# A trunk on eight cores: weight tensors in HBM in groups of 64 loads, rows of a load 512 KB apart

**Trace summary.** How to read it: one execution, slowest core, us unless ns; L and a number is a source line. 1 busy time by engine, 2 the same in 40 slices (tenths; PEclk the granted TensorE clock), 3 DMA queues, 4 the chain that set the end, 5 groups by cost and what they waited for, 6 DMA issues and landing times.

```text
span 916.4 us, 11597 instructions; the slowest of 8 cores (913.0 to 916.4 us)
## 1 busy us (share of the span) xinstructions
PE 762.5 (83%) x4605; PEld 624.1 (68%) x4605; DVE 535.5 (58%) x1123; ACT 264.9 (29%) x435; POOL 0.2 (0%) x4
## 2 busy tenths in 40 slices
PE   4089998799899879998799897999899955677765
PEld 2089998699899869998588675887699511222331
DVE  0946555423589976543799888989679732410000
ACT  1120010000201034210787767877511130030100
POOL 0000000000000000000000000000000000000000
PEclk9579999999999989999999999999999988989999
DMA  9999999999999999999999999999999999999997
GB/s 269 334 338 336 330 329 336 339 339 331 331 343 333 327 334 339 333 331 328 337 340 334 330 338 340 327 336 339 338 326 338 338 343 328 335 328 342 338 332 244
DMA packets 42251, 303.11 MB, mean 331 GB/s; under 512 B 4691, under 2 KB 5076, under 8 KB 5590
## 3 DMA queue, kind: packets, MB, share of 16 engines
q1 hardware_dynamic: 41760, 301.22, 97.5%
q10 hardware_dynamic: 438, 1.16, 0.4%
HBM read 302.10 MB, written 0.26 MB: 330 GB/s over the span
## 4 chain that ended last, share of the span: by engine, by line
DMA 49%; PE 30%; DVE 15%; ACT 3%; issue 2%; SPq 0%; ACTq 0%; DVEq 0%
DMA ring<-stream_in 45%; PE bank L608 16%; DVE ada_buf L1370 5%; PE bank L716 4%; PE bank L718 4%; PE bank L717 4%; DVE ring_lo L1415 3%; DMA small<-small_in 2%; DVE conv_out L1603 2%; DVE odd_taps L1603 2%; DMA ada_buf<-ada_in 1%; ACT w_hi L1088 1%; SPq L571 0%; PE bank L688 0%; PE bank L747 0%
## 5 line engine op out<-in xcount | busy, mean ns | idle before, releaser
L608 PE MATMUL bank<-h,ring 128*128 128x128 f32 (+3 forms) x2176 | 307.7, 302 | 40.0 <-ACT h L1106 29.0
L608 PEld LDWEIGHTS bank<-h,ring 128*128 128x128 f32 x2176 | 300.6, 196 | 48.5 <-ACT h L1106 26.5
L1370 DVE SCALAR_TENSOR_TENSOR ada_buf<-ada_buf,cond 128x1024 f32<-128x1024 f32 x144 | 170.9, 1219 | 21.0 <-DMA ada_buf<-ada_in 21.0
L1415 DVE TENSOR_TENSOR ring_lo<-ring,w_hi 128x1024 fp32r<-128x1024 f32 x132 | 155.1, 1221 | 18.7 <-ACT w_hi L1088 18.0
L1088 ACT ACTIVATE w_hi<-ring 128x1024 fp32r<-128x1024 f32 x132 | 135.8, 1062 | 55.3 <-DMA ring<-stream_in 28.8
L626 PE MATMUL bank<-ring,h 128*64 128x512 f32 (+2 forms) x384 | 76.8, 536 | 40.9 <-DMA ring<-stream_in 38.4
L716 PE MATMUL bank<-w_hi,h_hi 128*128 128x512 f32 x192 | 74.5, 388 | 13.0 <-DVE h_lo L1404 7.0
L626 PEld LDWEIGHTS bank<-ring,h 128*64 128x64 f32 x384 | 25.9, 142 | 87.0 <-DMA ring<-stream_in 53.5
L718 PE MATMUL bank<-ring_lo,h_hi 128*128 128x512 f32 x192 | 73.4, 382 | 0.0
L717 PE MATMUL bank<-w_hi,h_lo 128*128 128x512 f32 x192 | 73.1, 381 | 0.0
L608 PE MATMUL bank<-first_act,ring 128*128 128x192 f32 x352 | 59.7, 333 | 3.5 <-DMA ring<-stream_in 3.4
(11 more groups left out here) (204 smaller groups left out, 670.8 us busy)
## 6 DMA issues: line engine op xcount, KB each, us to landing
ring<-stream_in SPq DMA_DIRECT2D x214, 1024.0 KB, 30.2
ada_buf<-ada_in SPq DMA_DIRECT2D x72, 1024.0 KB, 29.4
ring<-stream_in SPq DMA_DIRECT2D x2, 512.0 KB, 8.2
x<-x_in ACTq DMA_DIRECT2D x1, 768.0 KB, 13.2
small<-small_in ACTq DMA_DIRECT2D x1, 290.5 KB, 19.8
out_x<-end_x SPq DMA_DIRECT2D x2, 128.0 KB, 1.7
mats<-ident_in ACTq DMA_DIRECT2D x1, 64.0 KB, 16.1
cond<-c_in ACTq DMA_DIRECT2D x1, 4.0 KB
```

What stands on the lines that cost most here:

```text
L608: mm = nc.tensor.matmul(out, ring[slot_at(b)][:, i, :], rhs, start=start, stop=stop)
L1370: V.scalar_tensor_tensor(w, w, 1.0, cond[:], ALU.mult, ALU.mult, accum_out=mods[:, i:i + 1]).then_inc(mod_cols.sem, 1)
L1415: V.tensor_tensor(ring_lo[slot_at(b)][:, i:i + HALF_BLOCK, :], ring[slot_at(b)][:, i:i + HALF_BLOCK, :], w_hi[g % HI_BUFS][:].bitcast(F32) ...
```

**Old kernel.**

| | before |
|---|---|
| time, median of 3 runs | 909.44 us (909.38 to 909.61) |
| profiled execution: time | 918.55 us |
| profiled execution: span of the slowest core | 916.4 us |
| spans of the 8 cores | 913.0 to 916.4 us |
| granted TensorE clock, 8 cores | 0.946 to 0.953 |
| TensorE matmuls, busy | 762.5 us (83%) |
| VectorE, busy | 535.5 us (58%) |
| ScalarE, busy | 264.9 us (29%) |
| HBM read by this core | 302.10 MB |
| packets of the loads' queue, share of 16 DMA engines | 97.5% |

**Reference program.**

```python
for l in range(DEPTH):                       # 2 layers
    mod = (silu(c) @ ada_w[l] + ada_b[l]).reshape(b, 9, 1, 1024)
    sh1, sc1, g1, sh2, sc2, g2, sh3, sc3, g3 = ...
    h = modulate(rmsnorm(x, ffn1_norm[l]), sh1, sc1)
    x = x + 0.5 * g1 * swiglu(h, ffn1_wi[l], ffn1_wo[l])     # 1024 -> 2 * 2816 -> 1024
    h = modulate(rmsnorm(x, mix_norm[l]), sh2, sc2)
    x = x + g2 * hybrid_mixer(h, ...)        # w_in, w_gate, four branch outputs, w_o
    h = modulate(rmsnorm(x, ffn2_norm[l]), sh3, sc3)
    x = x + 0.5 * g3 * swiglu(h, ffn2_wi[l], ffn2_wo[l])
```

**Change tried.** The host lays both tensors out anew. The loads are cut into groups of 64 (the last group filled up with zeros that are never read): 4 groups of `stream`, 2 of `ada`. Within a group the layout is partition-major, so a partition's 64 rows of 8 KB follow one another, and the 128 rows of any load are 64 x 8 KB = 512 KB apart. Sizes, order, number and targets of the loads are as before.

```diff
+GROUP = 64
...
                 if kind == "ada":
-                    sp.dma_start(ada_buf[slot][:], io["ada"][:, i]).then_inc(slot_loaded[slot].sem, 16)
+                    sp.dma_start(ada_buf[slot][:], io["ada"][i // GROUP, :, i % GROUP]).then_inc(slot_loaded[slot].sem, 16)
...
                 else:
-                    sp.dma_start(ring[slot][:], io["stream"][:, i]).then_inc(slot_loaded[slot].sem, 16)
+                    sp.dma_start(ring[slot][:], io["stream"][i // GROUP, :, i % GROUP]).then_inc(slot_loaded[slot].sem, 16)
...
+    def grouped(loads):
+
+        full = -(-len(loads) // GROUP) * GROUP
+        a = np.concatenate([loads, np.zeros((full - len(loads),) + loads.shape[1:], np.float32)])
+        return a.reshape(-1, GROUP, *loads.shape[1:]).swapaxes(1, 2)
+
     shared = {
-        "stream": np.stack(stream).reshape(BLOCKS, BLOCK, P, P).transpose(2, 0, 1, 3),
-        "ada": f["ada_w"].transpose(0, 2, 1).reshape(-1, ADA_BLOCK, P, D).transpose(2, 0, 1, 3),
+        "stream": grouped(np.stack(stream).reshape(BLOCKS, BLOCK, P, P).transpose(0, 2, 1, 3)),
+        "ada": grouped(f["ada_w"].transpose(0, 2, 1).reshape(-1, ADA_BLOCK, P, D).transpose(0, 2, 1, 3)),
```

More of the change, by code:

```diff
@@ L563, in _ @@
                 if kind == "ada":
-                    sp.dma_start(ada_buf[slot][:], io["ada"][:, i]).then_inc(slot_loaded[slot].sem, 16)
+                    sp.dma_start(ada_buf[slot][:], io["ada"][i // GROUP, :, i % GROUP]).then_inc(slot_loaded[slot].sem, 16)
                 elif i == BLOCKS - 1:
                     sp.dma_start(ring[slot][:, 0:BLOCK - DK, :],
-                                 io["stream"][:, i][:, 0:BLOCK - DK, :]).then_inc(slot_loaded[slot].sem, 16)
-                    sp.dma_start(ring[slot][:, BLOCK - DK:, :], io["stream"][:, i][:, BLOCK - DK:, :]).then_inc(
+                                 io["stream"][i // GROUP, :, i % GROUP][:, 0:BLOCK - DK, :]).then_inc(slot_loaded[slot].sem, 16)
+                    sp.dma_start(ring[slot][:, BLOCK - DK:, :], io["stream"][i // GROUP, :, i % GROUP][:, BLOCK - DK:, :]).then_inc(
                         end_loaded.sem, 16)
                 else:
-                    sp.dma_start(ring[slot][:], io["stream"][:, i]).then_inc(slot_loaded[slot].sem, 16)
+                    sp.dma_start(ring[slot][:], io["stream"][i // GROUP, :, i % GROUP]).then_inc(slot_loaded[slot].sem, 16)
             for c in range(2):
```

**Outcome.** Run time went up by 6.1%.

| | before | after |
|---|---|---|
| time, median | 909.53 us (909.38 to 911.44) | 965.3 us (964.5 to 967.35) |
| ratio | | 1.0608 (95%: 1.059 to 1.0625) |
| profiled span, slowest core | 916.4 us | 962.3 us |
| mean of the DMA traffic | 331 GB/s | 315 GB/s |
| TensorE matmuls, busy | 762.5 us | 776.8 us |

A forecast was written before the change was run, and what follows sets the result against it. The prediction took the kernel to be bound by its weight loads from end to end; a mean falling from 331 to 326 GB/s adds 14 us, 909.4 + 14 = about 924 us, with a range of 900 to 952 us.

The forecast's parts named there:

- the forecast side: Whole kernel: slower by over 0.2%, given a chance of 0.55.
- What bounds the kernel: Whole span: weight loads set the pace at 331 GB/s, compute engines don't; a rate change goes into time one for one.
- What the change touches: Rows of the loads: only addresses move, to 512 KB apart from 1,720 and 576 KB; such rows may collide.
- The size: All loads: mean rate falls from 331 to 326 GB/s, the lowest full slice, adding 14 us.
- the clear collision: All loads: a mean of 317 GB/s would add 40 us.
- The estimate from the Trainium skill: All loads: by copies at 207 against 214 GB/s for a 512 KB pitch, some 31 us longer.
- the sum: Whole kernel: 909.4 + 14 = about 924 us.
- The way to the other side: All loads: rows span 64 MB, not 215 MB; mean rises to 335 GB/s, about 898 us; faster by over 0.2%: 0.25.

**Why the time ended outside the range, on the forecast side.**

- **What bounds the kernel** (the weight loads from end to end, so a change of rate goes into the time one for one): right. The packets of the loads took some 893 of 916.4 us before and some 940 of 962.3 us after, 47 us more where the span grew by 46 us. Single instructions of VectorE and ScalarE took what they had taken; their idle time before loads grew.
- **What the change touches** (addresses alone, and the power of two between the rows): right for this distance, and the main cause of the outcome: the rows of each load lay 512 KB apart. With one row of padding for each partition and group, so that they were 520 KB apart, and all else as in the change, the kernel took 920.17 us beside 920.25 us for the kernel before, ratio 0.9997, at 330 GB/s. In the same group of runs the weight stream alone at 512 KB took 996.68 us, ratio 1.085. The conditioning weights alone at 512 KB, on another chip, took 1.021 of the kernel before (1.010 to 1.032). The Trainium skill, "DMA: Bandwidth & Descriptors", in its table's row "HBM row pitch at large powers of two", says that such a pitch slows copies and that a few KB of padding cure it; by that rule these traces agree, in the direction and in the cure. A power of two as such does no harm: with rows 8 KB apart the ratio was 1.0012.
- **The size** (a mean falling to 326 GB/s, so 14 us): this is the step that failed. The mean fell to 315 GB/s, and the timed loss was 56 us, four times the forecast; the time, 965.3 us, lies outside the range of 900 to 952 us. The 326 GB/s was the lowest full slice of one core of the kernel before. Such a slice measures how much a healthy layout wavers, and says nothing about how deep a collision goes; no row of the kernel before could size it. Another core of that execution had a slice of 312 GB/s, from which the same working gives 56 us, by luck alone. Even the clear collision that the prediction allowed for, a mean of 317 GB/s and 40 us, fell short.
- **The estimate from the Trainium skill** (copies at 207 GB/s with a pitch of 512 KB against 214 GB/s in full, so some 31 us): nearer than the sum, still too small. The measured mean rates were 315 and 331 GB/s, a loss of 5%, and the same kernel had 277 GB/s on another chip. For a pitch of 2 MB the same row of "DMA: Bandwidth & Descriptors" has 164 against 214 GB/s, a loss of 23%; with the weight stream at 2,048 KB apart the kernel ran at 154 GB/s here, 53% under 331, and took 1967.46 us, ratio 2.14. The row's figures are for copies of 16 KB rows between tensors in HBM. The measurement decides: for these loads, by all eight cores, they are too mild.
- **The way to the other side** (nearer rows are served better, 898 us): it did not happen. With rows 8 KB apart, each load in one piece, the kernel took 920.87 us beside 920.25 us, ratio 1.0012 (1.0002 to 1.0023). Nearness as such brings nothing and costs almost nothing.

Not settled is what sets the size of the loss at 512 KB. The weight stream alone at 512 KB took 1.085 of the kernel before on one chip, more than the 1.061 of the whole change in its own runs, and the whole change, run again on another chip, took 1.195. Nor does the loss go by bytes: in that last group the conditioning weights, a quarter of the bytes, lost 14 us between the medians where the whole lost 175 us. The chip, the place of the tensors in its memory and the moment differ between these runs, and nothing here separates them. Nor is it shown which rows meet: those of one load, of neighbouring loads, or of the two cores that slow down together. That the addresses fall on the same banks or channels is the prediction's reading; the runs show only that the distance matters.

**What to carry to other kernels.**

When a kernel is bound by its loads, work out the distance in bytes between the rows that one load reads, before and after any change of layout, filling up to a round number included. Keep it off large powers of two: 512 KB in all loads cost 6 to 20%, and 2,048 KB in the weight stream more than doubled the time, while 8, 520, 576 and 1,720 KB ran at 330 GB/s or more, and one unused row of 8 KB for each partition and group was a complete and cheap cure. For a range of times, don't size a collision from the scatter of a healthy run: leave much more room toward slower.

**What the runs showed of the hardware.**

- At a distance of 2,048 KB the rate was not only low but sank in the course of one execution, from 203 GB/s in the second slice to between 118 and 162 in the second half, its last slice aside, with the DMA engines shown as busy in nine tenths of nearly every slice. A busy DMA engine is no sign of a healthy rate.
- At 512 KB the loss differs widely for the same kernel: 1.061 of the kernel before in one group of runs, 1.195 in another, where the rate within one execution went from 206 to 344 GB/s.
- The two cores of a pair (0 and 1, 2 and 3, 4 and 5, 6 and 7) slowed together, and the pairs in part apart: in that execution the 25th slice has 244 and 240, 276 and 269, 317 and 319, 310 and 311 GB/s, while in the tenth all eight cores have 328 or more. The Trainium skill, "HBM Reference", section "Specifications (TRN2)", has the two cores of a pair share the memory's bandwidth; these slices agree with that, though they don't tell whether the two cores hinder each other.
- With the conditioning weights alone at 512 KB the rate fell to 266 GB/s while the first eight of their loads were under way, and was 322 to 338 GB/s soon after, although every second load was still one of them. The distance alone doesn't fix the rate.
